# Column-group head sums, two gate tiles evacuated early, and an output product of rounded parts

**Trace summary.** How to read it: one execution, slowest core, us unless ns; L and a number is a source line. 1 busy time by engine, 2 the same in 40 slices (tenths; PEclk the granted TensorE clock), 3 DMA queues, 4 the chain that set the end, 5 groups by cost and what they waited for, 6 DMA issues and landing times.

```text
span 3927.9 us, 61524 instructions
## 1 busy us (share of the span) xinstructions
PE 3807.7 (97%) x21402; PEld 3171.8 (81%) x21402; DVE 2856.7 (73%) x5178; ACT 1595.3 (41%) x2448; POOL 88.1 (2%) x101
## 2 busy tenths in 40 slices
PE   8999999999999999999999999999979999999998
PEld 8897799556977888888888888888748888888887
DVE  6533175896888799999887777776554997777776
ACT  5301052233138444444494444444321194444443
POOL 0000000000000000000000000000400000000000
PEclk9999999999999999999999999999979999999999
DMA  5213454475334555555515555555764415555554
GB/s 194 97 44 136 164 192 153 160 228 190 139 118 147 193 194 193 190 193 191 187 63 192 190 187 188 191 187 205 174 229 163 166 55 197 188 191 187 188 191 150
DMA packets 203774, 666.40 MB, mean 170 GB/s; under 512 B 35920, under 2 KB 46176, under 8 KB 202480
## 3 DMA queue, kind: packets, MB, share of 16 engines
q1 hardware_dynamic: 166816, 602.57, 44.0%
q0 software_dynamic: 12496, 52.53, 4.3%
q10 hardware_dynamic: 24320, 9.37, 0.9%
HBM read 637.20 MB, written 26.15 MB: 169 GB/s over the span
## 4 chain that ended last, share of the span: by engine, by line
PE 88%; DVE 8%; DMA 2%; ACT 1%; issue 1%; SPq 0%; DVEq 0%; ACTq 0%
PE psum L1116 27%; PE psum L1102 17%; PE psum L1104 9%; PE psum L659 5%; PE psum L719 5%; PE psum L1195 5%; PE psum L744 4%; PE psum L1290 3%; PE psum L1184 2%; DMA ring<-in_w 2%; DVE arena L2444 1%; PE psum L779 1%; PE psum L1082 1%; DVE arena L2445 1%; PE psum L1161 1%; DVE arena L2446 1%
## 5 line engine op out<-in xcount | busy, mean ns | idle before, releaser
L1116 PE MATMUL psum<-rows_split_odd,coef_split 128*128 128x512 f32 x2400 | 590.5, 396 | 3.6 <-DVE rows_split_odd L2588 3.6
L1116 PE MATMUL psum<-rows_split,coef_split 128*128 128x512 f32 x2208 | 532.1, 390 | 0.3 <-issue 0.3
L2593 DVE TENSOR_REDUCE work<-psum 128x256 f32<-128x512 f32 x360 | 248.9, 691 | 387.5 <-PE psum L1104 386.6
L1116 PEld LDWEIGHTS psum<-rows_split_odd,coef_split 128*128 128x128 f32 x2400 | 437.9, 188 | 104.9 <-issue 6.7
L1102 PE MATMUL psum<-input_split,rows_split 128*128 128x512 f32 x1440 | 513.9, 397 | 1.2 <-ACT arena L1574 1.2
L1102 PE MATMUL psum<-input_split,rows_split_odd 128*128 128x512 f32 x1440 | 510.0, 393 | 0.0
L1779 ACT ACTIVATE work<-work 128x256 f32<-128x256 f32 x360 | 150.7, 419 | 873.6 <-DVE work L2593 873.6
L2588 DVE TENSOR_TENSOR rows_split_odd<-ring,rows_split_odd 128x1024 fp32r<-128x1024 f32 x380 | 462.3, 1217 | 8.9 <-ACT rows_split_odd L1574 8.9
L1116 PEld LDWEIGHTS psum<-rows_split,coef_split 128*128 128x128 f32 x2208 | 402.0, 188 | 81.4 <-issue 0.9
L1574 ACT ACTIVATE rows_split_odd<-ring 128x1024 fp32r<-128x1024 f32 x380 | 400.6, 1055 | 158.8 <-PE psum L1116 154.7
L2588 DVE TENSOR_TENSOR rows_split<-ring,rows_split 128x1024 fp32r<-128x1024 f32 x364 | 442.7, 1217 | 5.3 <-ACT rows_split L1574 5.3
(11 more groups left out here) (457 smaller groups left out, 5324.5 us busy)
## 6 DMA issues: line engine op xcount, KB each, us to landing
ring<-in_u SPq DMA_DIRECT2D x384, 512.0 KB, 3.5
ring<-in_v SPq DMA_DIRECT2D x384, 512.0 KB, 3.4
ring<-in_w SPq DMA_DIRECT2D x372, 512.0 KB, 3.5
scratch_inj<-stage ACTq DMA_DIRECT2D x16, 512.0 KB, 5.8
arena<-scratch_inj POOLq DMA_DIRECT2D x7, 1024.0 KB, 7.8
scratch_cm<-work POOLq DMA_DIRECT2D x8, 512.0 KB, 5.7
scratch_cm<-arena POOLq DMA_DIRECT2D x8, 512.0 KB, 4.9
arena<-scratch_parked POOLq DMA_DIRECT2D x4, 1024.0 KB, 8.2
```

The lines of the kernel that those rows point to most:

```text
L1116: last = mm(bank(2 + 2 * i + f), CFR[:, b, c, P * i:P * i + P], parts[:, v, 512 * f:512 * f + 512], start=(first and c == 0 and v == 0), s ...
L2593: dve.tensor_reduce(AC[:, b, :], bank(b).rearrange("p (x t) -> p t x", x=2), AX, ALU.add)\
```

**Old kernel.**

- time, median of 3: 3935.71 us (3929.72 to 3935.75)
- profiled execution: 3929.86 us, span 3927.9 us
- TensorE busy: 3807.7 us, 97% of the span
- TensorE weight loads: 3171.8 us, 81% (beside the products)
- VectorE busy: 2856.7 us, 73%
- ScalarE busy: 1595.3 us, 41%
- share of TensorE in the chain that ended last: 88%
- weight tile (512 KB), issue to landing: 3.5 us median

**Task.**

```python
def l2norm(x):                                # per head, over 128 channels
    return x * lax.rsqrt(jnp.sum(x * x, axis=-1, keepdims=True) + EPS)
...
q = l2norm(q.astype(f32)) * (dk ** -0.5)      # in gdn_chunked
k = l2norm(k.astype(f32))
...
o_a = rmsnorm(o_a, gdn_norm_g[l]) * jax.nn.silu(gate_a.reshape(b, s, hA, GDN_DV))
...
def finish(y, u):                             # end of the state-space layer
    y = y.reshape(u.shape).astype(u.dtype) + d_skip * u
    val, gate = jnp.split(jax.nn.gelu(y) @ w_out, 2, axis=-1)   # 1024 x 2048
    return val * jax.nn.sigmoid(gate)
```

**Change tried.** The head sums write four groups of 32 output partitions, with a weight matrix of 32 columns each, where they wrote all 128 with a weight matrix of 128 columns. Of the eight gate tiles, four are multiplied ahead of the latent's row sum and one behind it, where it was two and three; ScalarE evacuates the first two right after the spread exponents. Of the 16 output tiles the last 14 are multiplied from rounded parts: ScalarE copies the high part of input and weights, VectorE subtracts it for the low part, TensorE does three products of one pass per block in place of one of two passes.

```diff
-for _name, _w in (..., ("pick", 2 * P - 1)):
+for _name, _w in (..., ("pick", 64)):
...
             def row_sums(out, src, first):
-                for h in range(NH):
-                    last = mm(out, pick[:, P - 1 - head_row(h):2 * P - 1 - head_row(h)], src[:, h, :], start=(first and h == 0), stop=(h == NH - 1),
-                              skip_group_check=True)
+                for j in range(2):
+                    for i in range(4):
+                        last = mm(out[group(i)], pick[:, 32 * j:32 * j + 32], src[:, 2 * i + j, :],
+                                  start=(first and j == 0), stop=(j == 1), skip_group_check=True)
...
             gates = strip(8, 8, H)
-            fill(gates, 16)
+            fill(gates, 32)
             rowsum(SQM, 2, S)
-            fill(gates, 24)
+            fill(gates, 8)
...
-            linear(8, 8, YT, S, between=lambda t: None if t else fill(rows, 2),
+            linear(PLAIN, 8, YT, S, between=lambda t: None if t else fill(rows, 2),
                    part=lambda k: None if k % 4 else L.take("y_gelu"))
-            linear(8, 8, YT, S, between=lambda t: sum_part(SQC, t - 1) if t else None)
+            c, l0 = UP_PARTS + MIX_PARTS, L.lin - PLAIN
+            for t in range(PLAIN, 16):
+                pe.wait_ge(sem("lin_free"), l0 + t - 1)
+                if t == PLAIN:
+                    pe.wait_ge(sem("parts_high"), c + 2)
+                pe.wait_ge(sem("parts_low"), c + 3 + t - PLAIN)
+                split_tile(t % 2, S, HR[:, :, 0, :], HR[:, :, 1, :], WEIGHT[t % 4])
+                if t > 8:
+                    sum_part(SQC, t - 9)
...
+            def gate_tile(t):
+
+                one(lambda ps: f(GT[:, t, :], ps[:, 0:S], ACT.Silu))
+
+            for t in range(2):
+                gate_tile(t)
             L.take("decay_args")
             L.give(f(DEC, DEC, ACT.Exp), "exp_done")
             L.take("latent_q_normed")
             L.give(f(SQM[:, 0:2, :], CKV, ACT.Square), "squares")
-            for t in range(8):
+            for t in range(2, 8):
                 if t == GATES_AHEAD:
                     root(R1[:, 0:S], R2[:, 0:S])
-                one(lambda ps: f(GT[:, t, :], ps[:, 0:S], ACT.Silu))
+                gate_tile(t)
...
-            evacuate(8, lambda t, ps: f(SG[:, t, :], ps[:, 0:S], ACT.Sigmoid))
-            squares_behind(SQC)
+            for i in range(2):
+                h = slice(4 * i, 4 * i + 4)
+                copy(HR[:, h, 0, :], YT[:, h, :]).then_inc(sem("parts_high"), 1)
+            for t in range(PLAIN, 4):
+                weight_high("ssm_out", t, 4, PLAIN, L.lin)
+            for t in range(8):
+                act.wait_ge(sem("lin_ready"), L.lin + t + 1)
+                f(SG[:, t, :], bank(t % 2)[:, 0:S], ACT.Sigmoid).then_inc(sem("lin_free"), 1)
+                if t:
+                    weight_high("ssm_out", t + 3, 4, PLAIN, L.lin)
+            for t in range(8, 16):
+                act.wait_ge(sem("lin_free"), L.lin + t + 1)
+                L.mark(f(SQC[:, t - 8, :], X[:, t - 8, 0:S], ACT.Square), "squares")
+                if t + 3 < 16:
+                    weight_high("ssm_out", t + 3, 4, PLAIN, L.lin)
+            L.lin += 16
...
+            c = UP_PARTS + MIX_PARTS
+            for i in range(2):
+                h = slice(4 * i, 4 * i + 4)
+                right_low(HR[:, h, 1, :], HR[:, h, 0, :], YT[:, h, :], c + 1 + i)
             L.take("row_turned")
             modulation_row(1, 2)
             L.give(cp(TMAX, ident[:, 0:16]), "rows_added")
+            for t in range(PLAIN, 10):
+                weight_low("ssm_out", t, 4, c + 3 + t - PLAIN)
             others(8)
...
-            evacuate(8, glu, 1)
+            dve.wait_ge(sem("lin_free"), L.lin)
+            for t in range(8):
+                dve.wait_ge(sem("lin_ready"), L.lin + t + 1)
+                glu(t, bank(t % 2), t % 2).then_inc(sem("lin_free"), 1)
+                if t < 6:
+                    weight_low("ssm_out", t + 10, 4, c + 11 + t)
+            L.lin += 8
+            dve.wait_ge(sem("lin_free"), L.lin)
```

More of the change, by code:

```diff
@@ L65 @@
 COLS1, _n = {}, 0
-for _name, _w in (("cos", S), ("sin", S), ("neg", P), ("causal", P), ("levels", LEVELS * P), ("sel", 4 * P), ("pick", 2 * P - 1)):
+for _name, _w in (("cos", S), ("sin", S), ("neg", P), ("causal", P), ("levels", LEVELS * P), ("sel", 4 * P), ("pick", 64)):
     COLS1[_name] = (_n, _w)
@@ L2988, in shape_constants @@
         np.concatenate(levels, 1), sel.reshape(P, -1),
-        np.tile(np.arange(2 * P - 1) == P - 1, (P, 1))], 1).astype(f)
+        np.tile(np.arange(64) % 33 == 0, (P, 1))], 1).astype(f)
     omega = (1.0 / (10000.0 ** (np.arange(256, dtype=f) / f(256)))).astype(f)
```

**Forecast.** TensorE, busy in 97% of the span, was taken as the bound. Savings of 7 + 6.5 + 8 = 21.5 us off 3935.7, and a little more, gave 3912 us, 8 in 10 between 3904 and 3920.

**After the run.** The edit saved 0.60% of the run time.

| | before | after |
|---|---|---|
| time, median | 3933.68 us (3929.72 to 3935.75, 4 runs) | 3907.98 us (3905.48 to 3913.76, 4 runs) |
| ratio | | 0.9940, 95% interval 0.9928 to 0.9951 |
| profiled execution | 3929.86 us, span 3927.9 us | 3907.98 us, span 3906.2 us |

What follows compares the result with a forecast made beforehand.

Steps and rivals of the forecast that it cites:

- Head sums: 48 TensorE passes of the head sums fall to 3.4 us; old passes counted at 218 ns, 7 us saved.
- Gate tiles: Two more tiles ahead of the latent's row sum shrink TensorE's 4.5 us and VectorE's 7.5 us idle times: 6.5 us saved.
- VectorE's own chain: In the gate stage, VectorE's own work was to leave it about 7 us of the saving.
- the extra wait: In the gate stage, TensorE was to wait briefly for a later gate, leaving 6.5 us of about 7 us.
- Output product: A split output tile costs TensorE 2.91 us where a plain one costs 3.49 us; fourteen save 8.1 us.
- the start: Start-up of the split output tiles, two copies and two subtractions more, falls under the two plain tiles; 0.3 us may leak.
- The strongest way to end slower: Output tiles' load, copy and subtraction in series, 5.8 us each against 3.49: 14 lose 32 us, about 3954 us.
- The sum: Whole kernel: 7 + 6.5 + 8 = 21.5 us off 3935.7 us, with a little more taken for the forecast.

Runs made afterwards that it cites:

- run 214: Not a run label: "run" is a verb here, passes into one group run 214 ns apart; the kernel with 16 such passes added measured 3918.04 us.

**Why the prediction was right.**

The prediction was right: faster, 3912 us with a range of 3904 to 3920, and 3907.98 us measured. The main cause of the gain is that TensorE, which is busy in 97% of the span, lost three pieces of work and waiting that nothing else hid. Measured one at a time, the head sums in column groups saved 10.1 us, the gate tiles 7.4 us and the output product of rounded parts 9.9 us, each with an interval of 4 to 5 us to either side; together they save 25.7 us.

- *Head sums, 7 us by the prediction.* The mechanism was right: 48 passes take 3.0 us instead of 12.6, forecast 3.4. That the column groups are the reason is shown: eight more products with the same narrow weights, but all into one group, cost 3.43 us, 214 ns a pass, where the same 16 passes spread over four groups take 1.0 us. The prediction counted the old passes at 218 ns instead of their 262, without saying why. The reason is a slow clock (granted clock 0.80) behind 2.2 us of idle time that stays, and work behind such a gap can go on paying for it. From the first sums to the spread that uses them the changed kernel saved 6.7 us in its profile. From the sums of the mixer's output to the next stage it saved 0.8: there 2.6 us were saved and 1.8 given back, nearly all because 36 passes behind another idle gap, of 2.61 us, took 9.72 us at a granted clock of 0.82 and not 8.04 at 1.00. That makes 7.5 us. In five profiles of kernels with the new sums the saving was 5.8 to 9.1, as the slow clock came or not. So 7 lies within it, and that one profile met it so closely is partly luck.
- *Gate tiles, 6.5 us.* The prediction took the new limit to be VectorE's own chain, at about 7 us, and took off a short wait of TensorE for a later gate. The number is near, but in part by luck. The stretch from the first gate tile to the key products went from 25.14 to 18.13 us, 7.0 less; VectorE still waited 1.02 us for the key products, so TensorE stayed the limit, and the extra wait didn't come. The sum left out the clock: of the 7.0 us, 4.5 are the idle time that went, and nearly all of the other 2.5 are the same passes at a granted clock of 1.00 instead of 0.86. The order needs the early evacuation: with the four tiles put ahead of the row sum but the first two evacuated as late as before, TensorE stood 6.2 us ahead of the third tile, for want of a PSUM bank, and the stretch took 27.0 us. Whether the early evacuation needs the order was not run.
- *Output product, 8.1 us less 0.3 for the start.* A split tile was to cost 2.91 us and a plain one 3.49; they measured 2.89 and 3.49. With the new loops and waits kept but the 14 tiles multiplied plainly, the stage was 8.35 us longer than in the changed kernel, so the passes are that much. The whole stage, from ScalarE's copy ahead of it to the end of the product's sums of squares, is 9.2 us shorter, 1.2 more than the 8 in the sum: 0.86 us goes with the old loop, whose wait between its halves (0.59 us) the prediction didn't count. The start leaked nothing that the trace shows: the first split tile follows the second plain one without idle time.
- *The strongest way to end slower*, that load, copy and subtraction run one behind the other, didn't happen: the eight first split tiles ran 2.89 us apart with no other engine's step in the chain of waits.
- *The sum.* By the terms 21.5 us, and the forecast took 23.7; by the stretches of the two profiles 23.7, by the medians 25.7. The terms were low by 0.5 us for the head sums, 0.5 for the gates and 1.2 for the output product, most of the last the loop. The other 2 us lie within the interval of the gain, 19 to 28 us, and no run shows where they come from.

**What to carry to other kernels.**

Sums and other products that need few output rows can go to different groups of 32 output partitions, where four of them overlap; check that they do write different groups, since into one group they cost as much as wide ones (214 ns a pass); their order among each other made no difference here. Where TensorE waits for a side result, put finished work ahead of that wait, and see to it that the buffers of that work are freed in time: the order alone made the stretch longer here. An idle gap costs more than its length where the slow clock follows it, so count the passes behind the gap at the clock that the trace grants them, and measure a saving up to the start of the next stage: of 2.6 us saved in the later sums 1.8 were given back behind the next gap.

**What the runs showed of the hardware.**

- TensorE overlaps passes of different column groups even where the program puts those of one group next to each other. With the two loops of the head sums exchanged, so that each group's four passes are neighbours, 16 passes took 1.09 us against 1.07. Passes into one group run 214 ns apart, so in the order of the program the 16 would have taken about 2.8 us (an estimate: 13 x 214 ns). The start times of the 16 passes in the trace are in both orders four waves of four (start times in us):

```
program order by groups:  303.222 .229 .236 .242   303.462 .469 .476 .482   303.678 ...   303.894 ...
pairs of one group:       303.884 .898 .915 .929   304.124 .138 .155 .169   304.340 ...   304.556 ...
```

- The Trainium skill, in "TensorE: Matmul & The Clock Gate", section "Why this matters for your kernels", says that products with few output rows run at the same time where each gets its own group of 32 output partitions, and gives 2.38 for three groups. This case's traces agree: 3.56 us became 1.00 with four. Its section "The mechanism" adds of matmuls "strict FIFO, no reordering"; the exchanged loops speak against that for passes of different column groups, and so does the kernel with 16 added passes into one group: three passes to other groups start at 311.05 us, ahead of the last added one (311.26), which stands before them in the program.
- The slow clock behind the same idle time was not the same in each execution. Behind 2.2 us of it the new head sums had a granted clock of 0.62 in one profile and 1.00 in another, and the 14.06 and 12.42 us of their stretch differ by that. Behind 2.61 us the same 36 passes took 9.72 us at 0.82 in the changed kernel and 8.04 at 1.00 in the kernel before.
